# A hybrid attention decoder step on eight cores: page gathers, first loads, settings and attention pieces put in another order

### What is the reference?

```python
def _fox_prompt(q, k, v, lf):
    ...
    s = jnp.einsum('bqhd,bkhd->bhqk', qi, k).astype(jnp.float32) * scale
    s = s + ci[..., None] - c_keys[:, :, None, :]
    ...
    p = jax.nn.softmax(s, axis=-1).astype(v.dtype)
    return jnp.einsum('bhqk,bkhd->bqhd', p, v)
    ...

def _fox_sample(q, k, v, lf, ck, cv, clf, page_table):
    b, t, h, dh = q.shape
    k_all = jnp.concatenate([ck[page_table].reshape(b, -1, h, dh), k.astype(ck.dtype)], axis=1)
    v_all = jnp.concatenate([cv[page_table].reshape(b, -1, h, dh), v.astype(cv.dtype)], axis=1)
    lf_all = jnp.concatenate([clf[page_table].reshape(b, -1, h).astype(jnp.float32), lf], axis=1)
    ...
    p = jax.nn.softmax(s, axis=-1).astype(v_all.dtype)
    return jnp.einsum('bhqk,bkhd->bqhd', p, v_all)

def _merge(x, o_a, o_b, rb, ga, gb, gla_norm_g, w_pa, w_pb, w_o, g, b):
    lead = x.shape[:-1]
    ob = o_b.astype(jnp.float32)
    ob = ob * lax.rsqrt(jnp.mean(jnp.square(ob), axis=-1, keepdims=True) + NORM_EPS) * gla_norm_g.astype(jnp.float32)
    ob = (ob.reshape(*lead, GLA_V) * jax.nn.silu(rb.astype(jnp.float32))).astype(x.dtype)
    y_a = o_a.reshape(*lead, FOX_W).astype(x.dtype) @ w_pa
    y_b = ob @ w_pb
    mixed = jax.nn.sigmoid(ga) * y_a + jax.nn.sigmoid(gb) * y_b
    return _layer_norm(ALPHA * x + mixed @ w_o, g, b)

def _ffn(x, w_gate, w_up, w_down, g, b):
    hdn = jax.nn.silu(x @ w_gate) * (x @ w_up)
    return _layer_norm(ALPHA * x + hdn @ w_down, g, b)
```

### Which lines change?

1. Gathers: each gather of a key page waits for one more finished tile of the last value unit, each gather of a value page for one more finished own panel; before, each group of eight was issued at once. The store of the keys goes ahead of the key gathers.
2. Start: the first weight load is one block of 256 columns in place of two, and the first input block is loaded, split and multiplied in three column parts; the third and fourth weight halves are loaded and split before the last two input blocks, ahead of the settings; the selector of heads arrives as bf16 and needs no cast. Fewer idle matmuls at the start, 9 for 12.
3. Attention: ScalarE scales the probabilities by the inverse sum, and VectorE computes only the inverse; the three parts of a score are multiplied pass by pass and not bank by bank; three small pieces move behind the scores of a later head; the GLA norm comes one head earlier.

```diff
--- before.py
+++ after.py
@@ -63,6 +63,11 @@
+def x_made(k):
+    return k + CH
 def rows_of(t):
@@ -119,8 +124,10 @@
 FOX_PIECES = {0: ["gss0", "gss1"], 1: ["slf", "sn"], 3: ["ssT"], 4: ["mrow"], 5: ["mB"], 6: ["den", "so"], 7: ["soT"]}
+AFTER_SCORES = [3, 4, 5]
 SCORED = [1, 2]
-GLA_NORM = 6
+GLA_NORM = 5
@@ -137,7 +144,7 @@
 X_LAST_LOW = slice(KD_AGAIN_AT, P)
-IDLE_START, IDLE_LN = 12, 14
+IDLE_START, IDLE_LN = 9, 14
...
@@ -380,24 +386,28 @@
             def inputs(k):
                 if k >= len(xs):
-                    sp.wait_ge(sem("x_low"), k - len(xs) + 1)
+                    sp.wait_ge(sem("x_low"), x_made(k - len(xs)))
                 sp.dma_start(xs[k % len(xs)][:, :], xsrc[:, k, :]).then_inc(sem(f"x_raw{k % len(xs)}"), 16)
-            first = KT // 4 * ALL_UNITS[0][1]
+            first, whole = ALL_UNITS[0][1], KT // 2 * ALL_UNITS[0][1]
             sp.dma_start(raw[0][:, 0:first], IN["w_all0"][0][:, 0:first]).then_inc(sem("w_first"), 16)
-            inputs(0)
-            sp.dma_start(raw[0][:, first:2 * first], IN["w_all0"][0][:, first:2 * first]).then_inc(sem("w_raw0"), 16)
+            for c in range(CH):
+                part = slice(CW * c, CW * c + CW)
+                sp.dma_start(xs[0][:, part], xsrc[:, 0, part]).then_inc(sem(f"x_first{c}"), 16)
+            sp.dma_start(raw[0][:, first:whole], IN["w_all0"][0][:, first:whole]).then_inc(sem("w_raw0"), 16)
             for k in range(1, 3):
                 inputs(k)
             weights_half(1)
-            for k in range(3, KT):
+            for k in range(3, KT - 2):
                 inputs(k)
-            for dst, src in [(sel[:, :], IN["sel"]), (consts[:, :, :], IN["consts"]), (bf[:, :], IN["b_f"]),
+            weights_half(2)
+            for k in range(KT - 2, KT):
+                inputs(k)
+            weights_half(3)
+            for dst, src in [(consts[:, :, :], IN["consts"]), (selb[:, :].bitcast(F32), IN["sel"]), (bf[:, :], IN["b_f"]),
                              (wa2[:, :], IN["w_a2"]), (half[:, :], IN["half"]), (gng[:, :], IN["gng"]),
                              (lnp[:, :, :], IN["lnp"]), (nb[:, :], IN["kmask"]), (sst[:, :, :], IN["state"])]:
                 sp.dma_start(dst, src).then_inc(sem("set"), 16)
-            weights_half(2)
-            weights_half(3)
             sp.dma_start(pages[:, :], IN["pages"].partition_broadcast(P)).then_inc(sem("pages_set"), 16)
@@ -456,11 +466,12 @@
                 add_late(f"vb{i}", vbs[0:LROWS, 1, 2 * P * i:2 * P * i + 2 * P])
+            pool.wait_ge(sem("k_read"), 3)
+            pool.dma_start(OUT["k"].rearrange("(j p) n -> p j n", p=P), kT[:, :, OWN:NS]).then_inc(sem("kv_stored"), 16)
             pool.wait_ge(sem("state_full"), 3)
             for p in range(NPAGE):
+                pool.wait_ge(sem("turn_full"), TURN_OF["v1", p] + 1)
                 gather(kc[:, p, :], IN["cache_k"], p, "kc_loaded")
-            pool.wait_ge(sem("k_read"), 3)
-            pool.dma_start(OUT["k"].rearrange("(j p) n -> p j n", p=P), kT[:, :, OWN:NS]).then_inc(sem("kv_stored"), 16)
             add_late("v1", vt[0:LROWS, 1, LAST, :])
@@ -468,6 +479,7 @@
             for p in range(NPAGE):
+                pool.wait_ge(sem("turn_full"), TURN_OF["q", 0] + p + 1)
                 gather(vc[:, p, :], IN["cache_v"], p, "vc_loaded")
@@ -478,6 +490,7 @@
             for p in range(NPAGE):
                 pool.tensor_tensor(kc[:, p, :], kc[:, p, :], qB[:, :], ALU.mult).then_inc(sem("kq_ready"), 1)
+                pool.wait_ge(sem("kq_ready"), p + 1)
@@ -487,7 +500,6 @@
                 pool.wait_ge(sem("mix_added"), h + 1)
             pool.wait_ge(sem("vc_loaded"), 16 * NPAGE)
-            pool.wait_ge(sem("kq_ready"), NPAGE)
             for h in range(SPLIT_V[0]):
@@ -495,7 +507,7 @@
                     pool.tensor_tensor(vcl[:, p, :], vc[:, p, :], f(vch[:, p, :]), ALU.subtract)\
                         .then_inc(sem("vc_low"), 1)
-                pool.wait_ge(sem("vc_low"), NPAGE // 2 * (n + 1))
+                    pool.wait_ge(sem("vc_low"), p + 1)
                 add_halves(SPLIT_V[n])
@@ -527,22 +539,34 @@
+            def first_keys():
+                high, low = parts(U_K0)
+                for c in range(CH):
+                    for n_pass, (w, x) in enumerate([(high, xh), (low, xh), (high, xl)]):
+                        if c == 0 and n_pass < 2:
+                            pe.wait_ge(sem(f"w_first_{('high', 'low')[n_pass]}"), 1)
+                        if n_pass != 1:
+                            pe.wait_ge(sem("x_low" if n_pass else "x_high"), c + 1)
+                        for p in range(2):
+                            mm(psum[:, 3 * p + c, 0:CW], w[:, 0, P * p:P * p + P], x[:, 0, CW * c:CW * c + CW],
+                               start=(n_pass == 0), stop=False)
             def keys(u, panels, bank, waits):
                 high, low = parts(u)
                 for k in range(KT):
+                    if u == U_K0 and k == 0:
+                        first_keys()
+                        continue
                     if waits and u != U_K0:
                             if n_pass < 2:
-                                part = ("high", "low")[n_pass]
-                                if k < KT // 4:
-                                    pe.wait_ge(sem(f"w_first_{part}"), 1)
-                                else:
-                                    pe.wait_ge(sem(f"w_{part}"), k // (KT // 2) + 1)
+                                pe.wait_ge(sem(f"w_{('high', 'low')[n_pass]}"), k // (KT // 2) + 1)
                             if n_pass != 1:
-                                pe.wait_ge(sem("x_low" if n_pass else "x_high"), k + 1)
+                                pe.wait_ge(sem("x_low" if n_pass else "x_high"), x_made(k))
                         for n, p in enumerate(panels):
@@ -748,14 +772,13 @@
                     pe.wait_ge(sem("ql_cleared"), 2)
                     pe.wait_ge(sem("probs_ready"), h)
+                passes = [(q_first, kT[:, 0, :])] if h == 0 else [(q, ks[h % 2]) for q in (qs[h % 2], ql[h % 2])]
+                for n, (q, k) in enumerate(passes):
+                    for c in range(CH):
+                        mm(psum[:, c, 0:CW], q[:, :], k[:, CW * c:CW * c + CW], start=(n == 0), stop=False)
                 for c in range(CH):
-                    out, cols = psum[:, c, 0:CW], slice(CW * c, CW * c + CW)
-                    if h == 0:
-                        mm(out, q_first[:, :], kT[:, 0, cols], start=True, stop=False)
-                    else:
-                        mm(out, qs[h % 2][:, :], ks[h % 2][:, cols], start=True, stop=False)
-                        mm(out, ql[h % 2][:, :], ks[h % 2][:, cols], start=False, stop=False)
-                    mm(out, selb[:, P * h:P * h + P], nb3[:, CW * c:CW * c + CW], start=False, stop=(c < CH - 1))
+                    mm(psum[:, c, 0:CW], selb[:, P * h:P * h + P], nb3[:, CW * c:CW * c + CW], start=False,
+                       stop=(c < CH - 1))
                 at = OWN - CW * (CH - 1)
@@ -892,6 +915,9 @@
                 if 0 < h < FH - 1:
                     scores(h + 1)
+                if h - 1 in AFTER_SCORES:
+                    for x in FOX_PIECES[h - 1]:
+                        PIECES[x]()
                 own("ga", h)
@@ -899,8 +925,9 @@
                 if h > 0:
                     mix(h - 1)
-                for x in FOX_PIECES.get(h, []):
-                    PIECES[x]()
+                if h not in AFTER_SCORES:
+                    for x in FOX_PIECES.get(h, []):
+                        PIECES[x]()
@@ -1011,36 +1038,33 @@
                 src = psum[rows, turn_bank(key), 0:width]
                 do(out, src, func, **more).then_inc(sem("turn_read"), 1)
-            first = KT // 4 * ALL_UNITS[0][1]
+            first, whole = ALL_UNITS[0][1], KT // 2 * ALL_UNITS[0][1]
             act.wait_ge(sem("w_first"), 16)
             do(wh0[:, 0:first], raw[0][:, 0:first], ACT.Copy).then_inc(sem("w_first_high"), 1)
-            for k in range(KT):
+            for c in range(CH):
+                part = slice(CW * c, CW * c + CW)
+                act.wait_ge(sem(f"x_first{c}"), 16)
+                do(xh[:, 0, part], xs[0][:, part], ACT.Copy).then_inc(sem("x_high"), 1)
+            for k in range(1, KT):
                 if k == 1:
                     act.wait_ge(sem("w_raw0"), 16)
-                    do(wh0[:, first:2 * first], raw[0][:, first:2 * first], ACT.Copy).then_inc(sem("w_high"), 1)
+                    do(wh0[:, first:whole], raw[0][:, first:whole], ACT.Copy).then_inc(sem("w_high"), 1)
                 if k == 3:
                     high(1)
-                act.wait_ge(sem(f"x_raw{k % len(xs)}"), 16 * (k // len(xs) + 1))
+                if k == KT - 2:
+                    high(2)
+                act.wait_ge(sem(f"x_raw{k % len(xs)}"), 16 * (k // len(xs) + (k % len(xs) > 0)))
                 do(xh[:, k, :], xs[k % len(xs)][:, :], ACT.Copy).then_inc(sem("x_high"), 1)
```

(86 more changed lines are left out.)

### What does the profiler show before the change?

One profiled execution on the slowest core, in us unless ns is written; L12 is line 12 of the kernel. 1 busy time (PEld: TensorE's weight loads), 2 busy tenths in 40 slices (PEclk: granted clock), 3 DMA queues, 4 the chain that ended last, 5 costly groups with the idle time before them and its releaser, 6 DMA issues.

```text
span 464.6 us, 8213 instructions; the slowest of 8 cores (449.6 to 464.6 us)
## 1 busy us (share of the span) xinstructions
PE 434.4 (94%) x3481; PEld 409.9 (88%) x3481; DVE 176.0 (38%) x310; ACT 146.0 (31%) x287; POOL 65.2 (14%) x69
## 2 busy tenths in 40 slices
PE   6989999999998996998999989999999999999992
PEld 3989999997997996976988877799899999999991
DVE  2746003874145520013388997433800000001224
ACT  3534117635234500114555663510310000000012
POOL 0004300051000142080260380000000000000000
PEclk9998999999999997999999999999999999999997
DMA  7786000320055473099994443349668886846601
GB/s 198 233 264 179 6 1 3 92 81 11 0 147 175 132 263 127 1 327 311 343 386 131 124 135 106 92 135 360 231 224 297 293 285 232 288 152 244 256 1 46
DMA packets 23239, 80.29 MB, mean 173 GB/s; under 512 B 3496, under 2 KB 5697, under 8 KB 22178
## 3 DMA queue, kind: packets, MB, share of 16 engines
q1 hardware_dynamic: 21330, 74.66, 48.6%
q0 software_dynamic: 1872, 5.10, 3.4%
HBM read 78.35 MB, written 1.40 MB: 172 GB/s over the span
## 4 chain that ended last, share of the span: by engine, by line
PE 67%; DVE 12%; DMA 8%; ACT 4%; issue 3%; another core or an unknown queue 2%; SPq 2%; POOL 1%; DVEq 0%; ACTq 0%
PE psum L718 35%; DMA raw<-w_all 5%; PE psum L571 5%; PE psum L573 5%; PE psum L572 4%; DMA xs<-xT 3%; PE psum L548 3%; PE psum L921 2%; PE psum L926 2%; DVE wl L1353 1%; DVE ks L1579 1%; ACT wh L998 1%; SPq L398 1%; PE psum L808 1%
## 5 line engine op out<-in xcount | busy, mean ns | idle before, releaser
L571 PE MATMUL psum<-wh,xh 128*128 128x256 f32 (+1 forms) x208 | 61.7, 297 | 8.5 <-ACT vt L1013 4.1
L572 PE MATMUL psum<-wl,xh 128*128 128x256 f32 (+1 forms) x208 | 60.8, 292 | 0.0
L573 PE MATMUL psum<-wh,xl 128*128 128x256 f32 (+1 forms) x208 | 60.7, 292 | 0.0
L718 PE MATMUL psum<-x,far 128*128 128x129 f32 x512 | 58.0, 274 | 0.1
L718 PEld LDWEIGHTS psum<-x,far 128*128 128x128 f32 x512 | 57.6, 191 | 0.6 <-issue 0.6
L571 PEld LDWEIGHTS psum<-wh,xh 128*128 128x128 f32 x208 | 41.1, 198 | 9.7 <-ACT vt L1013 4.3
L573 PEld LDWEIGHTS psum<-wh,xl 128*128 128x128 f32 x208 | 41.0, 197 | 0.0
L572 PEld LDWEIGHTS psum<-wl,xh 128*128 128x128 f32 x208 | 41.0, 197 | 0.0
L718 PE MATMUL psum<-xown,far 128*128 128x129 f32 x288 | 37.6, 284 | 2.4 <-issue 2.4
L718 PEld LDWEIGHTS psum<-xown,far 128*128 128x128 f32 x288 | 35.2, 198 | 3.9 <-issue 3.3
L1353 DVE TENSOR_TENSOR wl<-raw,wh 128x1024 fp32r<-128x1024 f32 (+1 forms) x20 | 24.5, 1232 | 27.6 <-ACT wh L998 27.5
(11 more groups left out here) (324 smaller groups left out, 763.9 us busy)
## 6 DMA issues: line engine op xcount, KB each, us to landing
far<-w_ffn SPq DMA_DIRECT2D x32, 512.0 KB, 4.7
far<-w_down SPq DMA_DIRECT2D x7, 1408.0 KB, 7.7
raw<-w_all SPq DMA_DIRECT2D x19, 512.0 KB
far<-w_own SPq DMA_DIRECT2D x18, 512.0 KB, 21.1
near<-w_ffn SPq DMA_DIRECT2D x12, 512.0 KB, 4.5
xs<-xT SPq DMA_DIRECT2D x8, 522.0 KB, 5.0
near<-w_own SPq DMA_DIRECT2D x8, 512.0 KB, 15.6
far<-w_merge SPq DMA_DIRECT2D x6, 512.0 KB, 7.3
```

What stands on the lines that cost most here:

```text
L571: mm(out, xh[:, k, cols_of(t)], high[:, k, :], start=(k == 0), stop=False)
L572: mm(out, xh[:, k, cols_of(t)], low[:, k, :], start=False, stop=False)
L573: last = mm(out, xl[:, k, cols_of(t)], high[:, k, :], start=False, stop=(k == KT - 1))
L718: ins = mm(out, w[:, k, :], x[:, k, :], start=(k == 0), stop=(k == w.shape[1] - 1))
```

### How fast was the old version?

| what, on core 7 | value |
|---|---|
| TensorE busy | 434.4 us, 94% of the span |
| VectorE, ScalarE, GpSimd busy | 176.0, 146.0, 65.2 us |
| DMA | 80.29 MB, mean 173 GB/s |
| first matmul of the keys starts (waits for the first input block) | 9.16 us |
| second input block lands | 10.9 us |
| GpSimd issues the eight key gathers from | 167.4 us on |
| VectorE scales one head's probabilities (128x1044), in the chain at 251.85 us | 0.77 us |
| ScalarE copies one input block (128x1044) | 1.09 us |

### Did it help?

Run time went down by 2.8%.

The kernel after takes 452.36 us, the median of 4 runs (451.64 to 453.66), beside 464.47 us for the kernel before on the same chip. The ratio is 0.9723, with a 95% interval of 0.9648 to 0.9799: faster, by some 12 us.

What follows compares the result with a forecast made beforehand. The slowest core, core 7, was taken to set the time, through ScalarE's pause beside the key gathers. 465.1 - 10.9 - 2.5 - 2.0 = 449.7 us, put at 451 us as the pause may only partly shrink; range 445 to 462 us.

Steps and rivals of the forecast that it cites:

- 10.9 us for the gathers: Last value tiles, core 7: spreading the key gathers removes ScalarE's 8.9 us pause; slowest core falls from 464.6 to 453.7 us.
- 2.5 us for the start: Start: weights ordered ahead of the last inputs take away TensorE's 3.0 us wait for split weights, 2.5 us of it counted.
- 2 us for attention: Attention: scaling moved from VectorE to ScalarE, with pieces reordered, saves 2 of TensorE's 4.4 idle us.
- The step that failed: Last value tiles, core 7: ScalarE's 8.9 us pause was read as its instructions waiting behind the key gathers' traffic.
- The column parts and the smaller first weight block: Head of the start: TensorE starts earlier, but the second input block still lands at 10.9 us, so no gain.
- VectorE's relief: Attention: the scaling, 0.77 us a head, leaves busy VectorE (57.43 us) for ScalarE (40.35 us), at some 1.1 us there.
- The prediction's rival: Pause not from gathers, hits some core as before; only 2 us of the rest show: 463 us; within 2% had 0.28.

### Why was the prediction right, and where its reasons were not?

**The size came out, in part by luck.** 451 us was forecast, in a range of 445 to 462 us, and 452.36 us was measured, 0.9723 of before. The terms behind it were not right one by one: 10.9 us for the gathers holds only with a line of code that the prediction passed over, 2.5 us for the start rest on a misread wait, and of 2 us for attention 1.2 came.

**The main cause.** In the kernel before GpSimd sends eight indirect gathers one right behind the other, and while it does so ScalarE can be held from its next read of a PSUM bank for 4 to 9 us. On the two slow cores, 5 and 7, this was a pause of 8.8 or 8.9 us in the last value tiles and shorter ones of 4.3 to 5.0 us in the query panels. The stages in which these gathers run became 11.5 us shorter on core 7 once each gather waited for a finished tile: 6.5 us in the value tiles, which is all that the prediction saw, and 5.0 us in the query panels. With the bursts put back into the kernel after, four cores paused again and the ratio to the kernel before rose to 0.988, from the 0.970 to 0.971 of two kernels that have the spread and differ from the kernel after in one other part; that is some 8 us of a gain of some 14. In the six kernels with spread gathers no core had a pause from 165 to 215 us.

**The step that failed: why the gathers hold ScalarE up.** The prediction read the pause as ScalarE's instructions waiting behind the gathers' traffic. With plain copies of the same 2 MB from the same place, at 231 GB/s, no core paused there. And the gathers of the log-forget values, at 3 GB/s, did hold ScalarE up for 4.9 us. It is the unbroken row of gather instructions and not their bytes. Whether such a row must be of indirect gathers, or only as long as theirs (9.6 us for eight, against 4.3 us for eight plain copies), was not tried. What within it holds ScalarE back stays open, and so does the choice of the cores: on one chip it was cores 4 to 7 in the kernel before, on the other cores 0 to 3 with the bursts put back, and there cores 1 and 3 took 461.7 us or more in all 19 executions of the kernel before, so it is no chance of one execution.

**The step that was left out: the terms are not independent.** The prediction took 10.9 us for the gathers by themselves. The spread alone in the kernel before gave 3.3 us (468.1 to 464.8 us, ratio 0.9925), as attention grew from 79.2 to 84.7 us: one VectorE scaling that takes 0.77 us was held for 5.99 us behind GpSimd's eight unbroken multiplications, on every core. With one more line, a wait of GpSimd after each of them, it took 1.46 us, attention 79.7 us and the ratio was 0.982. That line stands in the change; the prediction passed over it. Spread and wait together are thus worth some 8 us, as much as the put-back bursts cost, and the start and attention the rest of the 14. The Trainium skill, page "SBUF — State Buffer", section "Who interferes with whom", says that where VectorE in a two-port mode and GpSimd meet, the one that issues first has the shared port pair for its whole instruction and the other "fully blocks". The trace agrees with the blocking, but the 5.99 us spans over four of GpSimd's multiplications of some 1.29 us each: VectorE did not get in between them until the wait made room. In the kernel before, without the wait, it did get in (0.96 us); what decides that is not shown.

**The start: right in size on one chip, half of it from another part.** 2.5 us were counted out of a wait of TensorE for split weights of 3.0 us, all for the weights ordered ahead of the last inputs. The last gate tile came 2.7 us earlier on core 7, and also in the median of the cores (63.7 to 61.0 us). But only 1.8 us of that wait lay in the start; 1.2 us came between 130 and 160 us and stayed. Another 1.5 us came from a wait that the prediction didn't have: TensorE behind ScalarE's copies of the gate tiles, the first of which the change puts ahead of ScalarE's later weight split. 1.8 + 1.5 less the 0.6 us by which the keys came later is the 2.7 us. On the experiments' chip the start is worth more: in the median of the cores the last gate tile comes at 64.7 to 65.4 us in the three kernels with the old start and at 59.8 to 60.2 us in the four with the new order of weights. The order was not tried by itself. The column parts and the smaller first weight block were forecast to give nothing: undone, the last gate tile came at 60.2 us as with them. With them TensorE started on the keys 1.3 to 3.7 us earlier than in the kernel before, but on seven cores it ran dry until the second input block, and on core 7 it then ran at a granted clock of 0.50 for 5.6 us.

**Attention: half the size, and from another part.** 2 us were counted, with VectorE's relief as the reason, and 1.2 us came (79.2 to 78.0 us). The move of the scaling to ScalarE costs 0.6 us: with VectorE scaling again the stage took 77.4 us; ScalarE needs 1.17 us for what VectorE does in 0.79 us. With spread gathers and the wait, attention goes from 79.7 us in the old order with VectorE scaling to 77.4 us in the new one, so what is left of the change, its new order of pieces and scores, is worth 2.3 us there. Which piece does it was not tried.

**The slowest core.** The prediction let core 7 fall to where core 3 was and subtracted the rest. In fact core 7 fell to 448.7 us, the six cores that were not slow fell by 0.5 to 8.1 us, and core 3 stayed behind at 451.9 us because of a pause of its own, 8.2 us in the gate tiles, beside the log-forget gathers that the change leaves in one row. With those spread as well no core had any pause, but neither had one in a kernel that left them in a row (the kernel before with the spread and the wait), and the slowest core still spanned 452.1 us, as it was late by its start; so neither is shown, that their spread takes the pauses away or that they cost the kernel after time.

**The other side.** The prediction's rival, a pause that is not the gathers' doing and hits some core as before for 463 us, fell: with spread gathers the pause was on no core, and with the bursts put back it returned, at 464.5 us.

### What carries over to other kernels?

Don't send a row of indirect gathers from GpSimd without a break while other engines live by short waits: let each wait for a finished tile of the work beside it. When one engine's work is moved in time, ask what it will now run beside; a wait after each GpSimd multiplication of a row let VectorE in, and was worth 5 us for one line. And look at every core, and on more than one chip: cores 5 and 7 were the slow ones on one chip, and cores 1 and 3 on the other, from the same kernel.

### What did the hardware show that was not expected?

- ScalarE's pauses beside a row of gathers last from 4.0 to 10.0 us. In the value tiles of the kernel before they are of about 4 us, two on each of cores 4 and 6, or of nearly 9 us, one on each of cores 5 and 7. The two long ones end 2.2 and 2.3 us after the end of the last gather; in the kernel with the bursts put back three such pauses end 2.2 to 2.9 us after it. The cores with the shorter pauses lost some 3 us up to the sampled row's query, those with the long ones 10 to 12 us. VectorE is held too: 7.5 us on core 7 of the kernel before, beside the value gathers, ahead of the mask of the GLA scores.
- A VectorE instruction of 0.77 us was held up by back-to-back GpSimd multiplications of some 1.29 us in one kernel, to 5.99 us in all, on all eight cores. In another, which differs only in when the gathers and the store of the keys are sent, it took 0.96 us.
- A head start of TensorE that ended in 3.7 us without work was paid back at half clock: 5.6 us at 0.50 on core 7 of the kernel after. The clock fell on four other cores too; on two, with 3.0 and 1.8 us without work, the clock stayed at 1.00.
